# A level-by-level triangular inverse and the work behind a chunked recurrence: where the transposed copy comes from, and the order on three engines

**Trace summary.** The page is one execution under the profiler, slowest core; times in us unless marked ns, Lnnn a source line. Parts: engine busy times, 40 slices in busy tenths (PEclk is TensorE's granted clock), DMA queues, the critical chain, the costliest instruction groups (busy, mean ns, idle before and its releaser), DMA issues.

```text
span 3903.9 us, 62643 instructions
## 1 busy us (share of the span) xinstructions
PE 3710.5 (95%) x23884; PEld 3168.2 (81%) x23884; DVE 2337.3 (60%) x3651; ACT 1792.1 (46%) x2664; POOL 8.4 (0%) x16
## 2 busy tenths in 40 slices
PE   7999999999999999999989999999899999999997
PEld 7977779899997688999867999976787877776654
DVE  7565535756746464675644656523555555688887
ACT  6521344434642245355333444333444444577776
POOL 0000000000000000000000000000000000000000
PEclk9999999999999999999999999999899999999999
DMA  5431455454541354455311555530355555699996
GB/s 204 141 114 55 141 159 176 157 179 161 168 145 59 96 176 155 164 181 182 114 44 55 180 188 183 181 114 17 130 183 173 183 175 184 228 329 339 338 335 254
DMA packets 181891, 657.77 MB, mean 168 GB/s; under 512 B 20209, under 2 KB 22257, under 8 KB 181057
## 3 DMA queue, kind: packets, MB, share of 16 engines
q1 hardware_dynamic: 180576, 648.39, 49.7%
q0 software_dynamic: 1120, 6.67, 0.5%
HBM read 653.92 MB, written 1.05 MB: 168 GB/s over the span
## 4 chain that ended last, share of the span: by engine, by line
PE 87%; DVE 9%; ACT 3%; issue 2%; DMA 0%; DVEq 0%; ACTq 0%; POOL 0%; SPq 0%
PE bank L781 14%; PE bank L783 14%; PE bank L782 14%; PE bank L1154 6%; PE bank L1156 5%; PE bank L1155 5%; PE bank L1664 3%; PE bank L383 3%; PE bank L1178 3%; PE bank L1180 3%; PE bank L1179 3%; PE bank L603 2%; PE bank L624 1%; PE bank L348 1%; DVE moe_w_low L1277 1%
## 5 line engine op out<-in xcount | busy, mean ns | idle before, releaser
L1277 DVE TENSOR_TENSOR moe_w_low<-ring,moe_w_high 128x1024 fp32r<-128x1024 f32 x528 | 639.8, 1224 | 261.8 <-ACT moe_w_high L1217 254.2
L1217 ACT ACTIVATE moe_w_high<-ring 128x1024 fp32r<-128x1024 f32 x528 | 555.7, 1060 | 327.5 <-PE bank L1156 215.2
L820 DVE TENSOR_TENSOR gates_w_low<-ring,gates_w_high 128x1024 fp32r<-128x1024 f32 x244 | 296.6, 1223 | 210.9 <-ACT gates_w_high L805 210.9
L1154 PE MATMUL bank<-moe_w_high,picked_high 128*128 128x512 f32 (+4 forms) x968 | 390.2, 403 | 27.0 <-DVE moe_w_low L1277 26.9
L1156 PE MATMUL bank<-moe_w_high,picked_low 128*128 128x512 f32 (+4 forms) x968 | 383.0, 396 | 0.0
L1155 PE MATMUL bank<-moe_w_low,picked_high 128*128 128x512 f32 (+4 forms) x968 | 382.5, 395 | 0.0
L805 ACT ACTIVATE gates_w_high<-ring 128x1024 fp32r<-128x1024 f32 x244 | 257.0, 1056 | 243.0 <-PE bank L783 243.0
L781 PE MATMUL bank<-first_x_high,first_w_high 128*128 128x256 f32 x848 | 244.6, 288 | 1.3 <-DVE first_w_low L820 1.1
L782 PE MATMUL bank<-first_x_high,first_w_low 128*128 128x256 f32 x848 | 242.2, 286 | 0.0
L783 PE MATMUL bank<-first_x_low,first_w_high 128*128 128x256 f32 x848 | 242.1, 285 | 0.0
L1154 PEld LDWEIGHTS bank<-moe_w_high,picked_high 128*128 128x128 f32 (+4 forms) x968 | 164.6, 170 | 90.2 <-DVE moe_w_low L1277 31.6
(11 more groups left out here) (497 smaller groups left out, 9467.3 us busy)
## 6 DMA issues: line engine op xcount, KB each, us to landing
ring<-in_moe SPq DMA_DIRECT2D x528, 512.0 KB, 4.8
ring<-in_w_in SPq DMA_DIRECT2D x186, 512.0 KB, 3.5
ring<-in_w_ffn SPq DMA_DIRECT2D x132, 512.0 KB, 3.5
ring<-in_even_ffn SPq DMA_DIRECT2D x132, 512.0 KB, 3.5
ring<-in_mod_w SPq DMA_DIRECT2D x96, 512.0 KB, 3.5
ring<-in_w_branch SPq DMA_DIRECT2D x48, 512.0 KB, 3.5
ring<-in_w_mem SPq DMA_DIRECT2D x32, 512.0 KB, 4.2
ring<-in_even_in SPq DMA_DIRECT2D x20, 512.0 KB, 3.4
```

What stands on the lines that cost most here:

```text
L820: subtract(low[:, s % 3, :], ring[:, g % RING, :], high[:, s % 3, :], ALU.subtract)\
L1154: mm(out, xh, wh, start=i == 0, stop=False)
L1217: nc.scalar.activation(high[:, (s0 + q) % 3, :], ring[:, (g0 + q) % RING, :], ACT.Copy).then_inc(c.sem("high_ready"), 1)
L1277: tt(low[:, (s0 + q) % 3, :], ring[:, (g0 + q) % RING, :], high[:, (s0 + q) % 3, :], ALU.subtract)\
```

**Starting point.**

| what | us |
|---|---|
| median of three runs | 3904.61 |
| the profiled execution's own time | 3905.68 |
| span of its trace | 3903.9 |
| TensorE (matmul) busy in the span | 3710.5 (95%) |
| VectorE busy | 2337.3 (60%) |
| ScalarE busy | 1792.1 (46%) |
| granted TensorE clock, 1202 to 1261 (inverse of layer two), share of full speed | 1.00 |
| granted TensorE clock, 1322 to 1355 (behind its recurrence) | 0.79 |
| 16 products of 128x64 with 128x128 weights (L1823), start 350.94 | 2.00 |
| 32 score products (L1859), start 1336.17 | 2.99 |
| the spread's 32 products (L576), layer one and layer two | 4.30 and 4.85 |
| last products of the recurrence (L1837) in layer two, start and duration | 1317.59 and 2.00 |
| a memory slab (w_mem), from issue to landing, median | 4.2 |
| a slab's high part on ScalarE (L805) | 1.06 |
| squares of the memory (L2242), four instructions | 2.17 |

**Computes.**

```python
def gated_delta_rule(q, k, v, beta, g):          # chunks of 64 tokens, 8 heads
    ...
    m = jnp.where(strict, jnp.einsum('bnhid,bnhjd->bnhij', kb, kc) * decay, 0.0)
    rhs = jnp.concatenate([vc * bc[..., None], kb * jnp.exp(gc)[..., None]], axis=-1)
    sol = lax.linalg.triangular_solve(m, rhs, left_side=True, lower=True, unit_diagonal=True)
    u, w = sol[..., :dv], sol[..., dv:]
    ...
    def step(state, xs):
        qd, kd, a, uu, ww, cd = xs
        v_new = uu - jnp.einsum('bhck,bhkv->bhcv', ww, state)
        o = jnp.einsum('bhck,bhkv->bhcv', qd, state) + jnp.einsum('bhij,bhjv->bhiv', a, v_new)
        state = state * cd[..., None, None] + jnp.einsum('bhck,bhcv->bhkv', kd, v_new)
        return state, o
...
# deltanet_branch: o is normed over each head, times dn_norm, times silu(z)
# dsa_branch, for each block of 128 queries:
score = jax.nn.relu(jnp.einsum('bthd,bsd->bths', iqb, ik))
score = jnp.einsum('bths,bth->bts', score, iwb)
_, sel = lax.top_k(jnp.where(admissible[None], score, -jnp.inf), k_sel)
...
# memory_branch
mk, mv = jnp.split(mem_n @ w_mem_kv, 2, axis=-1)   # mem_n = rmsnorm(mem, norm_mem[l])
```

**Patch.** Pl is no longer kept up by a product and a subtraction at levels 1 to 4; at levels 2 to 5 TensorE transposes X, and ScalarE copies the result out of PSUM into Pl. Behind the recurrence, TensorE takes the scores of the first 128 queries first, then half of the sparse values' transposes, the sums, the other half, the spread and the scores of the last 128 queries. ScalarE and VectorE follow, ScalarE with the memory's high parts behind the sparse values, and with the five mods rows set one by one among the ReLUs, the squares and the first three slabs' rounding. The amount of work behind the recurrence stays the same.

```diff
@@ TensorE, inverse
                         last.then_inc(*te.filled(("ny", l, lev, g)))
+                        if lev > 1:
+                            pe.wait_ge(*te.take(("turn", l, lev, g)))
+                            ps = te.bank
+                            for i in range(4):
+                                last = nc.tensor.transpose(ps[:, i * P:(i + 1) * P], X[:, 4 * g + i, :], ident)
+                            last.then_inc(*te.filled(("turn", l, lev, g)))
                     for g in range(4):
+                        if lev > 1:
+                            pe.wait_ge(*c.empty(("turn", l, lev, g)))
...
-                        if lev < 5:
-                            pe.wait_ge(*te.take(("np", l, lev, g)))
-                            ps = te.bank
-                            for i in range(4):
-                                last = mm(ps[:, i * P:(i + 1) * P], Y[:, 4 * g + i, :], Pl[:, 4 * g + i, :], start=True, stop=True)
-                            last.then_inc(*te.filled(("np", l, lev, g)))
@@ TensorE, behind the recurrence (scores(p) and sparse_values(j) hold the old loops' bodies)
+                pe.wait_ge(*c.at("index_rope", l))
+                scores(0)
+                for j in range(2):
+                    sparse_values(j)
+                pe.wait_ge(*c.at("squared", ("o2", l)))
+                token_sums(te, k, ("o2", l), sq8, DNH, NP2)
+                for j in range(2, 4):
+                    sparse_values(j)
                 token_spread(te, k, ("o2", l), nrm, DNH, NP2, 2)
...
+                scores(1)
                 some_mods(l, MODS_IN[0] - mod_next[l])
@@ ScalarE, inverse
+                        if lev > 1:
+                            act.wait_ge(*c.full(("turn", l, lev, g)))
+                            ps = c.bank(("turn", l, lev, g))
+                            af(Pl[:, 4 * g:4 * g + 4, :], ps[:, :].rearrange("p (a b) -> p a b", b=P), ACT.Copy).then_inc(*sc.emptied(("turn", l, lev, g)))
@@ ScalarE, behind the recurrence (relus(p) holds the old loop's body)
-                for i in range(KT):
-                    raw_high(sc, ("mem", l), memn, v["norm_mem"][:, 8 * l:8 * l + 8], mem_x[0], i, c.at("mem_loaded", l))
...
+                relus(0)
+                token_root(sc, ("o2", l), nrm, 32, 1.0 / P)
+
+                for j in range(4):
...
+                    af(vtok[:, kt, h0 * P:(h0 + 4) * P], ps[:, :], ACT.Copy).then_inc(*sc.emptied(("svt", l, j)))
+                for i in range(KT):
+                    raw_high(sc, ("mem", l), memn, v["norm_mem"][:, 8 * l:8 * l + 8], mem_x[0], i, c.at("mem_loaded", l))
+                mod_rows(1)
+                relus(1)
                 for j in range(4):
                     ins = af(sq8[:, 2 * j:2 * j + 2, :], memn[:, 2 * j:2 * j + 2, :], ACT.Square)
                 ins.then_inc(*sc.count("squared", ("mem", l)))
+                mod_rows(1)
+                for q in range(3):
+                    mem_high(q, 0)
+                    mod_rows(1)
@@ VectorE, inverse
-                        ins = tt(X[:, s4, :], X[:, s4, :], per(ps), ALU.subtract)
-                        if lev < 5:
-                            ins.then_inc(*ve.emptied(("nx", l, lev, g)))
-                            dve.wait_ge(*c.full(("np", l, lev, g)))
-                            ps = c.bank(("np", l, lev, g))
-                            ins = tt(Pl[:, s4, :], Pl[:, s4, :], per(ps), ALU.subtract)
-                            ins.then_inc(*ve.emptied(("np", l, lev, g)))
-                        else:
-                            ins.then_inc(*ve.emptied(("nx", l, lev, g)))
+                        tt(X[:, s4, :], X[:, s4, :], per(ps), ALU.subtract).then_inc(*ve.emptied(("nx", l, lev, g)))
@@ VectorE, behind the recurrence (scored(p) holds the old loop's body)
-                for i in range(KT):
-                    raw_low(ve, ("mem", l), memn, v["norm_mem"][:, 8 * l:8 * l + 8], mem_x[0], mem_x[1], i)
...
+                scored(0)
                 token_inverse(ve, ("o2", l), nrm, 32)
...
                 tt(A[:, 24:32, :], A[:, 24:32, :], o, ALU.mult).then_inc(*ve.count("dn_done", l))
...
+                for i in range(KT):
+                    raw_low(ve, ("mem", l), memn, v["norm_mem"][:, 8 * l:8 * l + 8], mem_x[0], mem_x[1], i)
+                scored(1)
```

More of the change, by code:

```diff
@@ L1838, in _, with scores, sparse_values @@
                     last.then_inc(*te.filled(("o", l, ch)))
-                pe.wait_ge(*c.at("squared", ("o2", l)))
-                token_sums(te, k, ("o2", l), sq8, DNH, NP2)
-                for j in range(4):
+                def scores(p):
+                    for j in range(4):
+                        pe.wait_ge(*te.take(("score", l, p, j)))
+                        ps = te.bank
+                        r = slice(64 * (j % 2), 64 * (j % 2) + 64)
+                        for i in range(2):
+                            last = mm(ps[:, i * T:i * T + P * (p + 1)], Bq[r, 24 + 2 * (j // 2) + i, p * P:(p + 1) * P], ixk[r, 0:P * (p + 1)], start=True, stop=True)
+                        last.then_inc(*te.filled(("score", l, p, j)))
+                def sparse_values(j):
                     kt, h0 = j // 2, 4 * (j % 2)
@@ L1849, in _ @@
                     last.then_inc(*te.filled(("svt", l, j)))
-                token_spread(te, k, ("o2", l), nrm, DNH, NP2, 2)
[L1851 to L1860, removed]
+                pe.wait_ge(*c.at("index_rope", l))
[6 more added lines that the diff above has]
+                    sparse_values(j)
+                token_spread(te, k, ("o2", l), nrm, DNH, NP2, 2)
+                scores(1)
                 some_mods(l, MODS_IN[0] - mod_next[l])
@@ L2218, in _, with relus @@
                 mem_high = round_high(sc, stream, f"mem{l}", ring, mem_w[0])
-                for i in range(KT):
-                    raw_high(sc, ("mem", l), memn, v["norm_mem"][:, 8 * l:8 * l + 8], mem_x[0], i, c.at("mem_loaded", l))
[L2221 to L2228, removed]
+                def relus(p):
                     for j in range(4):
@@ L2237, in _ @@
                         af(relu[:, n % 2, :, 0:nk], src, ACT.Relu).then_inc(*sc.emptied(("score", l, p, j)))
-                mod_rows(MODS_IN[0] - 10)
-                for q in range(3):
-                    mem_high(q, 0)
+                relus(0)
+                token_root(sc, ("o2", l), nrm, 32, 1.0 / P)
+                for j in range(4):
+                    kt, h0 = j // 2, 4 * (j % 2)
+                    act.wait_ge(*c.full(("svt", l, j)))
+                    ps = c.bank(("svt", l, j))
+                    af(vtok[:, kt, h0 * P:(h0 + 4) * P], ps[:, :], ACT.Copy).then_inc(*sc.emptied(("svt", l, j)))
[3 more added lines that the diff above has]
+                relus(1)
                 for j in range(4):
@@ L2243, in _ @@
                 ins.then_inc(*sc.count("squared", ("mem", l)))
+                mod_rows(1)
+                for q in range(3):
+                    mem_high(q, 0)
+                    mod_rows(1)
+                assert mods_read == MOD_GROUPS * l + MODS_IN[0]
                 for q in range(3, 16):
@@ L2694, in _, with scored @@
                         rope_step(j)
-                for i in range(KT):
-                    raw_low(ve, ("mem", l), memn, v["norm_mem"][:, 8 * l:8 * l + 8], mem_x[0], mem_x[1], i)
+                def scored(p):
+                    nk = P * (p + 1)
+                    for j in range(4):
+                        dve.wait_ge(*c.empty(("score", l, p, j)))
+                        for i in range(2):
+                            h = 2 * (2 * (j // 2) + i) + j % 2
+                            prev = k["admit"][:, P * p:P * p + nk] if h == 0 else score[p][:, 0:nk]
+                            dve.wait_ge(*ve.last())
+                            stt(out=score[p][:, 0:nk], in0=relu[:, (4 * p + j) % 2, i, 0:nk], scalar=iw[:, 8 * p + h:8 * p + h + 1],
+                                        in1=prev, op0=ALU.mult, op1=ALU.add).then_inc(*ve.count("scored", (l, 4 * p + j)))
+                scored(0)
                 token_inverse(ve, ("o2", l), nrm, 32)
```

**Effect.** Change in run time: -0.59%.

The changed kernel took 3883.08 us (median of five runs, 3876.27 to 3887.51) against 3905.63 us for the kernel before in five runs. The ratio is 0.9941 with a 95% interval of 0.9927 to 0.9956, about 23 us less (17 to 29). The profiled execution, at 3876.27 us, is the fastest of the five. Part of its lead lies ahead of any changed code: between 100 and 200 us its granted TensorE clock was 1.00, where the profiled execution of the kernel before had 0.96, and level 1 of layer one's inverse began at 266.68 us instead of 269.04.

The account below looks back on a forecast made before the run. TensorE was taken to bound both stretches, through idle time and slow clock. Memory GEMM 5 us earlier per layer, about 10 in two layers, 11 at most with the inverse; likeliest 10: 3894.5 us, range 3887 to 3902.

Parts of the forecast that it names:

- The failed step: In the inverse: 16 banks of transposes replace 16 of products, 3.65 against 3.84 us for four, gaining at most 0.8 us per layer.
- The wait at a level's start: In the inverse: the 1.51 us of idle time stays, because the next mask still queues behind the last subtraction, now X's.
- The order behind the recurrence: Behind the recurrence: reordered work starts the memory GEMM about 3.5 us earlier, 5 with its warm clock, per layer; two layers about 10.
- the 2.63 us wait ahead of the sums of squares: Behind the recurrence: scores and transposes fill it and keep the clock up; sums need about 4.0 us, mods begin 4.5 us earlier.
- the second row: In the mods: waits about 2.5 us behind ReLUs and squares, and may cost a cold group, 1.7 us.
- the third: In the mods: the third row waits some 3.5 us behind the first memory slab's landing and rounding; may cost a cold group, 1.7.
- The memory GEMM's 2.72 us of idle time: At the memory GEMM's start behind the mods: the idle time of 2.7 us goes.
- its slow start: At the memory GEMM: its own cold start, about 1.7 us, goes.
- The strongest way to slower: In the mods: the clock stays low through all five groups, four cost 1.7 us more each; 3910 us; slower had chance 0.08.

**Why the prediction was right in its direction and half of its sum, and wrong on the inverse.**

Forecast were 3894.5 us (3887 to 3902); measured were 3883.08 us. The time fell as forecast, by 23 us instead of 10. The missing half is the inverse: it was to gain 0.8 us per layer at most and became 7.35 us shorter in layer one and 7.25 in layer two, because a transpose holds TensorE half as long as a product at the same clock.

**The failed step: the transposes were priced at the wrong clock.** The change drops a product that keeps up the transpose of the inverse and transposes the inverse instead. The forecast took a bank of four transposes at a quarter of a row in which 16 took 3.65 us, nearly the price of four products, and so gave the inverse 0.8 us per layer at most. That row stood behind the recurrence and its sums of squares, where the clock was at its lower level. The trace of the kernel before shows the same operation at both levels. One line's instructions (count, shortest, median and longest duration in ns), first L1744 in the inverse, then L1848 behind the sums:

```profile
L1744 PE MATMUL bank<-consts,arena x32: 272/273/331, 259.3 to 1200.2; 128*128 128x128 f32 x32
```

```profile
L1848 PE MATMUL bank<-consts,arena x32: 421/421/454, 397.3 to 1331.2; 128*128 128x128 f32 x32
```

And the stretches of the kernel before that hold L1848 in layer two, L1744 and a mods group (modulation products) that ran quickly; the column behind POOL's is the granted clock as a share of 2.4 GHz, so that 0.50 is 1.2 GHz:

```profile
1328.10:1331.20 3.10, 3.10 (x16) 3.10 (x17) 0.35 (x1) 1.90 (x4) 0.00 (x0) 0.50 0.00 0
...
268.40:268.95 0.55, 0.55 (x4) 0.34 (x4) 0.55 (x2) 0.09 (x1) 0.00 (x0) 1.00 0.85 186
...
1352.20:1355.70 3.50, 3.50 (x17) 1.23 (x16) 0.00 (x0) 0.00 (x0) 0.00 (x0) 1.00 0.60 185
```

Ahead of layer two's inverse two banks of these transposes followed each other:

```profile
1199.38 1.09 PE L1744 MATMUL bank<-consts,arena 128*128 128x128 f32 x8
1200.31 3.74 PE L1756 MATMUL bank<-arena,squares 128*128 128x128 f32 x32
```

They held TensorE 0.93 us, less than 0.5 a bank, so the price was in the trace of the kernel before. In the inverse the clock is 1.00, and in the changed kernel a bank of transposes costs 0.44 us there against 0.89 for products. Sixteen banks per layer make 16 x 0.45 = 7.2 us; measured were 57.23 against 49.88 us in layer one. The counts gave a second warning: the 3.84 us row of products held 32 records for 16 products, the 3.65 us row 16 records for 16 transposes. Half the records in nearly the same time called for a look at the clock under each row: it was 1.00 under the first and 0.50 under the second. With the changed inverse alone the kernel gained 12.5 us (0.9968, 0.9956 to 0.9980). With X turned by an ordinary product, all else as changed, it gave about 16 us back, and a level took 12.50 us, as long as before the change, where transposes made it 10.67. So the shorter operation on TensorE is the cause, and not the subtraction that VectorE lost.

**The wait at a level's start: right.** Forecast as unchanged, since the next mask queues behind the last subtraction, X's instead of Pl's. TensorE's waits for the mask in layer one (total us, times, longest), before and after:

```profile
PE bank L1756 <- DVE squares L2620: 6.0, 4, 1.5
```

```profile
PE bank L1756 <- DVE squares L2639: 6.1, 4, 1.6
```

**The order behind the recurrence: near in size, 10 us forecast, 12.1 measured** with that part changed alone (0.9969, 0.9958 to 0.9981), but not by its terms. Index scores and transposes were to gain 4.5 us per layer by filling the 2.63 us wait ahead of the sums of squares and keeping the clock up. The wait shrank to 0.66, but in the profiled execution of the changed kernel the clock fell within the sums all the same: granted in full up to their start, it was 0.60 and 0.67 in the two layers' sums, which took 5.94 and 5.38 us, not 4.0. The mods began 1.8 and 3.4 us earlier, not 4.5. The forecast price was sound: it doubled a row of 16 records (8 products, two records each) for the 32 records of the sums, and with the order behind the recurrence changed alone layer one's sums ran in 3.73 us at a clock of 1.00. What failed was the assumption that filled idle time keeps the clock up: of eight sums behind the shorter wait (the changed kernel and three variants, one profiled execution each) two took 3.73 us and six 5.38 to 5.94, while all four behind the 2.63 us wait took 5.87 to 6.99. What decides between the two is open.

In the mods the waits were only to change places, with a loss of about 1 us per layer (4.5 us gained ahead of them, 3.5 us by the start of the memory GEMM); instead the mods gained 1.5 and 3.0 us. The waits came smaller than forecast: the second row waited 1.82 us (2.5 forecast), the third 3.11 (3.5), and the group behind a wait was slow only in layer one (5.10 against 3.62 us). The memory GEMM's 2.72 us of idle time went as forecast, and so did its slow start, worth 1.45 us (1.7 forecast). That the sum came near 10 us is luck in part: less gained ahead of the mods, more within them.

**The strongest way to slower, a low clock through all five mods groups (3910 us), did not come:** in the profiled execution one of ten groups was slow. A first row's wait of 3.71 us with a slow group behind it (6.45 us) came when ScalarE read the mods rows in one block again, and then the memory GEMM started 47.5 us after the recurrence's last copy, as before the change (47.4).

**What to carry to other kernels.**

Price an operation from a row that ran at the clock of the stretch where it will run, and look at the granted clock and the record count of that row first: the same transpose took 273 ns here and 421 ns there. Where TensorE bounds a recursion that needs both X and its transpose, turning X by transposes cost half of a second product chain, and an idle engine could carry the copy. Work brought forward pays only as far as the next reader of a shared bank keeps up: here the early scores paid only together with new places for ScalarE's row reads.

**What the runs showed of the hardware.**

Four transposes of 128x128 in f32 held TensorE 0.44 us at the full clock, four products of the same shape with the same identity matrix 0.89 us, a factor of 2.0. The Trainium skill's page "TensorE: Matmul & The Clock Gate" (Terms) names a transpose mode that is 4x faster for FP32, without saying than what. Between the two operations measured here the factor is 2.0, and for them the measurement decides.

Sums with two output columns were quick in layer one (3.73 us, granted clock 1.00) and slow in layer two (5.85 us, 0.61) of one execution, behind the same 0.66 us of idle time. Repeated executions of one kernel differed by up to 15 us (3888.24 to 3903.03 in twelve runs), so single terms of one or two microseconds can be read only in a trace, and there for that execution.
